# Both latent projections in one block, and the sums of squares of two input projections moved

**Trace summary.** One profiled execution on the slowest core, in us unless ns is written; L12 is line 12 of the kernel. 1 busy time (PEld: TensorE's weight loads), 2 busy tenths in 40 slices (PEclk: granted clock), 3 DMA queues, 4 the chain that ended last, 5 costly groups with the idle time before them and its releaser, 6 DMA issues. The chain is left out here.

```text
span 3488.9 us, 47213 instructions
## 1 busy us (share of the span) xinstructions
PE 3133.0 (90%) x19758; PEld 2321.0 (67%) x19758; DVE 1606.5 (46%) x2310; ACT 939.1 (27%) x1365; POOL 418.8 (12%) x433
## 2 busy tenths in 40 slices
PE   7999879987999999999999988689979987887886
PEld 6778568876788888887777866466658863322232
DVE  5657335454566346644444444466643443111113
ACT  4333222222333223333333321233432211000000
POOL 2221002221000000000000001433201001111110
PEclk9999659998999999999999999799999997999997
DMA  3332331215233433344222224411045548999998
GB/s 125 115 127 97 121 95 28 76 33 184 101 98 98 137 125 97 98 136 143 79 73 85 73 109 166 153 61 61 31 159 195 181 160 322 423 423 424 424 392 341
DMA packets 148855, 555.42 MB, mean 159 GB/s; under 512 B 20672, under 2 KB 53120, under 8 KB 129576
## 3 DMA queue, kind: packets, MB, share of 16 engines
q1 hardware_dynamic: 106720, 426.79, 33.3%
q0 software_dynamic: 36800, 114.37, 8.7%
q10 hardware_dynamic: 5128, 11.30, 0.9%
HBM read 467.28 MB, written 105.02 MB: 164 GB/s over the span
## 5 line engine op out<-in xcount | busy, mean ns | idle before, releaser
L1688 ACT CAST have_w_hi<-have_w_raw 128x1024 fp32r<-128x1024 f32 (+1 forms) x146 | 149.8, 1026 | 493.3 <-PE ff_acc L55 474.5
L53 PE MATMUL ff_acc<-have_x_hi,have_w_hi 128*128 128x512 f32 x704 | 275.1, 391 | 2.0 <-DVE have_w_lo L1828 2.0
L54 PE MATMUL ff_acc<-have_x_lo,have_w_hi 128*128 128x512 f32 x704 | 274.6, 390 | 0.0
L55 PE MATMUL ff_acc<-have_x_hi,have_w_lo 128*128 128x512 f32 x704 | 274.6, 390 | 0.0
L1828 DVE TENSOR_TENSOR have_w_lo<-have_w_raw,have_w_hi 128x1024 fp32r<-128x1024 f32 (+1 forms) x146 | 174.2, 1193 | 151.9 <-ACT have_w_hi L1688 150.9
L53 PE MATMUL ff_acc<-ff_f_hi,have_w_hi 128*128 128x512 f32 x480 | 189.7, 395 | 23.2 <-DVE ff_f_lo L1837 23.2
L53 PE MATMUL in_acc<-in_x_hi,in_w_hi 128*128 128x512 f32 x432 | 175.9, 407 | 16.9 <-DVE in_x_lo L1511 14.9
L55 PE MATMUL ff_acc<-ff_f_hi,have_w_lo 128*128 128x512 f32 x480 | 189.4, 395 | 0.0
L54 PE MATMUL ff_acc<-ff_f_lo,have_w_hi 128*128 128x512 f32 x480 | 187.9, 391 | 0.0
L3622 DVE TENSOR_TENSOR ex_h<-ex_ap,ex_s 128x256 f32<-128x256 f32 x34 | 14.4, 425 | 338.7 <-ACT ex_s L3588 338.7
L54 PE MATMUL in_acc<-in_x_lo,in_w_hi 128*128 128x512 f32 x432 | 170.0, 393 | 0.0
(11 more groups left out here) (629 smaller groups left out, 6700.2 us busy)
## 6 DMA issues: line engine op xcount, KB each, us to landing
wide_b_lo<-in_w SPq DMA_DIRECT2D x24, 2048.0 KB, 39.9
wide_a_lo<-in_ew SPq DMA_DIRECT2D x48, 1024.0 KB, 38.1
wide_a_hi<-in_w SPq DMA_DIRECT2D x24, 2048.0 KB, 35.7
have_w_raw<-in_w_up SPq DMA_DIRECT2D x88, 512.0 KB, 3.5
wide_b_hi<-in_w SPq DMA_DIRECT2D x20, 2048.0 KB, 36.3
wide_w<-in_ew SPq DMA_DIRECT2D x20, 1024.0 KB, 38.0
have_w_raw<-in_w_in SPq DMA_DIRECT2D x37, 512.0 KB, 3.5
have_w_raw<-in_w_down SPq DMA_DIRECT2D x32, 512.0 KB, 3.6
```

The costliest lines, as they stand in the source:

```text
L53: pe.matmul(out, w_hi, x_hi, start=first, stop=False)
L54: pe.matmul(out, w_hi, x_lo, start=False, stop=False)
L55: return pe.matmul(out, w_lo, x_hi, start=False, stop=last)
L1688: nc.scalar.copy(w_hi[:, j % 3, 0:width], w_raw[:, j % 2, 0:width]).then_inc(w_hi_done, 1)
```

**Starting point.**

| | us |
|---|---|
| median of 3 runs | 3486.61 (3483.96 to 3490.53) |
| profiled execution, its own time | 3490.41 |
| its span | 3488.9 |
| TensorE busy | 3133.0 (90%) |
| DVE busy | 1606.5 (46%) |
| ScalarE busy | 939.1 (27%) |
| POOL busy | 418.8 (12%) |
| granted TensorE clock from 39 to 49 us | 0.66 of full speed |
| granted TensorE clock from 1628 to 1652 us | 0.74 of full speed |

**Computes.**

```python
def rmsnorm(x, g):
    xf = x.astype(jnp.float32)
    y = xf * lax.rsqrt(jnp.mean(xf * xf, axis=-1, keepdims=True) + NORM_EPS)
    return y.astype(x.dtype) * g
...
        h = rmsnorm(x, norm1_g[l])
        proj = h @ w_in[l]
...
    q = (rmsnorm_2(c_q, q_norm_g) @ w_uq).reshape(B, S, N_HEADS, QK_DIM)
    kv = (rmsnorm_2(c_kv, kv_norm_g) @ w_ukv).reshape(B, S, N_HEADS, QK_NOPE + V_DIM)
```

**Change tried.** Three places change. In the first `norm_dense_stage` the running sum of squares is made by DVE between its splits instead of by POOL. In the second one the 32 column matmuls are issued halfway through the products of the first two tiles instead of ahead of them. And the two calls of `dense_stage` become one `latent_stage`: 28 output tiles in one block, weights for all of them kept in SBUF and requested four tiles at a time, the first four by POOL's queue and everything else by SyncE's, the columns of the second norm after tile 4 and its spread after tile 10, a ring of four output buffers, and stores issued by SyncE. The columns are made from the two squared tiles directly, by accumulation in PSUM. `dense_stage` is removed.

```diff
@@ -1462,9 +1129,10 @@
                             if k == KT - 1:
                                 mm.then_inc(acc_ready, 1)
             else:
-                columns(0, sq_sum)
-                columns(DT, sum_2).then_inc(ss_ready, 1)
                 for k in range(KT):
+                    if k == KT // 2:
+                        columns(0, sq_sum)
+                        columns(DT, sum_2).then_inc(ss_ready, 1)
                     for j in range(2):
                         mm = products(j, 0, k)
                         if k == KT - 1:
@@ -1510,6 +1178,11 @@
                     dve.wait_ge(x_hi_done, k + 1)
                     nc.vector.scalar_tensor_tensor(out=x_lo[:, k, :], in0=x_raw[:, k % 4, :], scalar=gains[:, k:k + 1], in1=x_hi[:, k, :],
                                                    op0=ALU.mult, op1=ALU.subtract).then_inc(x_split, 1)
+                    if k >= 1:
+                        dve.wait_ge(sq_ready, k + 1)
+                        if k >= 2:
+                            dve.wait_ge(sum_ready, k - 1)
+                        nc.vector.tensor_tensor(sq_sum[:, :], sq[:, 0, :] if k == 1 else sq_sum[:, :], sq[:, k % 3, :], ALU.add).then_inc(sum_ready, 1)
                 low_part(2)
             if inner is not None:
                 dve.wait_ge(rms_ready, 1)
...
 
         @block.gpsimd
         def _(pool):
-            for k in range(1, KT if inner is None else 1):
-                pool.wait_ge(sq_ready, k + 1)
-                if k >= 2:
-                    pool.wait_ge(sum_ready, k - 1)
-                nc.gpsimd.tensor_tensor(sq_sum[:, :], sq[:, 0, :] if k == 1 else sq_sum[:, :], sq[:, k % 3, :], ALU.add).then_inc(sum_ready, 1)
             if inner is not None:
                 pool.wait_ge(rstd_ready, 2)
                 pool.dma_start(inner_rows, rows_f[:, :]).then_inc(f_stored, 16)
...
+def latent_stage(nc, latents, w_q, w_kv, qT, kvT, V, C):
+
+    KT, NQ, NT, TURN, CHUNKS, RING = 2, 12, 28, 3, 7, 4
+    WIDTH = KT * P
+    gains = [VEC["q_norm"], VEC["q_norm"] + 1, VEC["kv_norm"], VEC["kv_norm"] + 1]
+    low_after = {1: 2, 3: 3, 6: 4, 10: 5, 14: 6}
+    SPREAD_AFTER, KV_COLUMNS, KV_RATES, KV_SPREAD = 1, 4, 5, 10
+    with ExitStack() as ctx:
+        sb = lambda n, s, d=F32: ctx.enter_context(nc.sbuf_tensor(f"lt_{n}", s, d))
+        sem = stage_semaphores(nc, ctx, "lt")
+        x_raw, sq = sb("x_raw", [P, 2 * KT, SEQ]), sb("sq", [P, 2 * KT, SEQ])
+        x_hi, x_lo = sb("x_hi", [P, 2 * KT, SEQ], F32R), sb("x_lo", [P, 2 * KT, SEQ], F32R)
+        w_raw = sb("w_raw", [P, NT, WIDTH])
+        w_hi, w_lo = sb("w_hi", [P, NT, WIDTH], F32R), sb("w_lo", [P, NT, WIDTH], F32R)
+        o_buf = sb("o_buf", [P, RING, SEQ])
+        rstd, diag = sb("rstd", [P, 2, SEQ]), sb("diag", [P, 2, DT, P])
...
+        part = lambda t, c: t[:, 4 * c:4 * c + 4, :].rearrange("p t c -> p (t c)")
+        block = ctx.enter_context(nc.Block(no_gpsimd_drain=True))
+
+        def load_weights(eng, c):
+            src = w_q[4 * c:4 * c + 4] if 4 * c < NQ else w_kv[4 * c - NQ:4 * c - NQ + 4]
+            eng.dma_start(w_raw[:, 4 * c:4 * c + 4, :], src.rearrange("t p c -> p t c")).then_inc(w_loaded[c], 16)
+
+        @block.sync
+        def _(sp):
+            for k in range(KT):
+                sp.dma_start(x_raw[:, k, :], latents[k]).then_inc(x_loaded[k], 16)
+            sp.wait_ge(w_loaded[0], 16)
+            load_weights(sp, 1)
+            for k in range(KT, 2 * KT):
+                sp.dma_start(x_raw[:, k, :], latents[k]).then_inc(x_loaded[k], 16)
+            for c in range(2, CHUNKS):
+                load_weights(sp, c)
+            for i in range(NT):
+                sp.wait_ge(acc_free, 2 * i + 2)
+                sp.dma_start(qT[i] if i < NQ else kvT[i - NQ], o_buf[:, i % RING, :]).then_inc(stored[i % RING], 16)
+            for u in range(RING):
+                sp.wait_ge(stored[u], 16 * NT // RING)
+
+        @block.gpsimd
+        def _(pool):
+            load_weights(pool, 0)
+
+        @block.scalar
+        def _(act):
+            def high_part(c):
+                act.wait_ge(w_loaded[c], 16)
+                nc.scalar.copy(part(w_hi, c), part(w_raw, c)).then_inc(w_hi_done, 1)
+
+            def split_and_square(k):
+                act.wait_ge(x_loaded[k], 16)
+                nc.scalar.activation(x_hi[:, k, :], x_raw[:, k, :], ACT.Copy, scale=V[:, gains[k]:gains[k] + 1]).then_inc(x_hi_done, 1)
+                nc.scalar.activation(sq[:, k, :], x_raw[:, k, :], ACT.Square).then_inc(sq_ready, 1)
+
+            def root(s):
+                act.wait_ge(ss_ready, s + 1)
+                nc.scalar.activation(rms[:, s, :], aux[:, 0, 0:DT], ACT.Sqrt, bias=C[:, CONST["eps6"]:CONST["eps6"] + 1],
+                                     scale=1.0 / WIDTH).then_inc(rms_ready, 1)
+
+            def keep_rates(s):
+                act.wait_ge(spread_ready, s + 1)
+                nc.scalar.copy(rstd[:, s, :], aux[:, :, :].rearrange("p a b -> p (a b)")).then_inc(rstd_ready, 1)
+
+            high_part(0)
+            split_and_square(0)
+            split_and_square(1)
+            high_part(1)
+            root(0)
+            split_and_square(2)
+            split_and_square(3)
+            keep_rates(0)
+            high_part(2)
+            high_part(3)
+            root(1)
+            high_part(4)
+            high_part(5)
+            high_part(6)
+            keep_rates(1)
+
+        @block.tensor
+        def _(pe):
+            def products(i, h, k):
+                x, ks, hs = k if i < NQ else KT + k, slice(k * P, (k + 1) * P), slice(h * HALF, (h + 1) * HALF)
+                return split_matmuls(pe, acc[:, (2 * i + h) % (2 * TURN), :], w_hi[:, i, ks], w_lo[:, i, ks], x_hi[:, x, hs], x_lo[:, x, hs],
+                                     k == 0, k == KT - 1)
+
+            def columns(s):
+                pe.wait_ge(sq_ready, KT * (s + 1))
+                if s:
+                    pe.wait_ge(rstd_ready, s)
+                for t in range(DT):
+                    for k in range(KT):
+                        mm = pe.matmul(aux[:, 0, t:t + 1], sq[:, KT * s + k, t * P:(t + 1) * P], ones[:, 0:1], start=k == 0, stop=k == KT - 1,
+                                       skip_group_check=True)
+                mm.then_inc(ss_ready, 1)
+
+            def spread(s):
+                pe.wait_ge(diag_ready, s + 1)
+                for h in range(2):
+                    mm = pe.matmul(aux[:, h, :], ones, diag[:, s, 4 * h:4 * h + 4, :].rearrange("p a b -> p (a b)"), start=True, stop=True)
+                mm.then_inc(spread_ready, 1)
+
+            pe.wait_ge(w_lo_done, 1)
+            for k in range(KT):
+                pe.wait_ge(x_split, k + 1)
+                for i in range(TURN):
+                    for h in range(2):
+                        mm = products(i, h, k)
+                        if k == KT - 1:
+                            mm.then_inc(acc_ready, 1)
+                    if k == 0 and i == TURN - 1:
+                        columns(0)
+                    if k == KT - 1 and i == SPREAD_AFTER:
+                        spread(0)
+            for i in range(TURN, NT):
+                pe.wait_ge(w_lo_done, i // 4 + 1)
+                if i == NQ:
+                    pe.wait_ge(x_split, 2 * KT)
+                for h in range(2):
+                    pe.wait_ge(acc_free, 2 * (i - TURN) + h + 1)
+                    for k in range(KT):
+                        mm = products(i, h, k)
+                    mm.then_inc(acc_ready, 1)
+                if i == KV_COLUMNS:
+                    columns(1)
+                if i == KV_SPREAD:
+                    spread(1)
+
+        @block.vector
+        def _(dve):
+            tt = nc.vector.tensor_tensor
+
+            def low_part(c):
+                dve.wait_ge(w_hi_done, c + 1)
+                tt(part(w_lo, c), part(w_raw, c), part(w_hi, c), ALU.subtract).then_inc(w_lo_done, 1)
+
+            def split(k):
+                dve.wait_ge(x_hi_done, k + 1)
+                nc.vector.scalar_tensor_tensor(out=x_lo[:, k, :], in0=x_raw[:, k, :], scalar=V[:, gains[k]:gains[k] + 1], in1=x_hi[:, k, :],
+                                               op0=ALU.mult, op1=ALU.subtract).then_inc(x_split, 1)
+
+            def rates(s):
+                dve.wait_ge(rms_ready, s + 1)
+                nc.vector.reciprocal(inv[:, s, :], rms[:, s, :]).then_inc(inv_ready, 1)
+                dve.wait_ge(inv_ready, s + 1)
+                tt(diag[:, s, :, :], ident.unsqueeze(1).to_broadcast([P, DT, P]), inv[:, s, :].unsqueeze(2).to_broadcast([P, DT, P]),
+                   ALU.mult).then_inc(diag_ready, 1)
+
+            low_part(0)
+            split(0)
+            split(1)
+            low_part(1)
+            rates(0)
+            split(2)
+            split(3)
+            dve.wait_ge(rstd_ready, 1)
+            for i in range(NT):
+                s = 0 if i < NQ else 1
+                if i == NQ:
+                    dve.wait_ge(rstd_ready, 2)
```

(193 more changed lines are left out.)

**After the run.** The kernel now needs 0.54% less time.

The changed kernel takes 3468.74 us (median of 10 runs, 3453.93 to 3475.12), the kernel before 3485.39 us (median of 10, 3476.18 to 3492.92). The ratio is 0.9946, with a 95% interval of 0.9935 to 0.9957: faster by about 0.5%, which is some 17 us by the medians. The profiled execution has a span of 3465.0 us against 3488.9.

What follows compares the result with a forecast made beforehand. The prediction took TensorE, multiplying or idle for inputs, to set the time in all three places. Gains of 5.7, 3.0 and 19.1 us sum to 27.8 off 3486.6, so 3458.8; predicted 3459 us, range 3453 to 3466.

Steps and rivals of the forecast that it cites:

- First projection: First input projection: no wait for POOL's sums, cheaper columns, products at the raised clock; gain 2.5 + 0.9 + 2.3 = 5.7 us.
- One premise: First projection: DVE has room between its splits, so its sums should be ready when TensorE gets to them.
- Second projection: Second input projection: 32 columns behind four products' worth of raised clock take about 3.9 us instead of 6.95; gain 3.0 us.
- Latent block: Latent projections in one block: TensorE needs 87.5 us instead of 106.6, without the 12.94 us idle stretch; gain 19.1 us.
- First, the columns: Latent projections: the columns were put at 3.9 us within the 87.5 us.
- Third, the start: Latent projections: a start 0.5 us later, since four weight tiles instead of two must land first.
- What might have made it slower: Latent output: stores and weight loads share one queue, 28 tiles take 4.0 us instead of 2.7; 36 us more; slower: chance 0.02.
- That time saved early arrives at the end: All three places: what follows shifts by the same amount, up to the expert stage, whose transfers begin only after the attention.

**Why the forecast had the direction and missed the size.**

The kernel became 17 us faster by the medians; the forecast was 27.8 us and 3459 us, and the measured 3468.74 us lie above the end of its range, 3466. The main cause of the gain is the latent block: with that block alone the kernel took 3475.16 us against 3489.24, and the trace shows 106.2 us from the first to the last latent product become 92.4. Within the block it is mostly the overlap that pays: with the kv latents requested only behind the q products TensorE idled 9.33 us between the two, the stretch took 103.8 us instead of 95.0, and the kernel was back at 3483.64 us. The missing barrier and loop and the deeper buffers together leave 2.4 us of gain there, net of dearer columns. By the traces 11.2 us of the forecast gain are missing; 10.0 of them are in the latent block and 2.0 in the second projection, and 0.7 us of gains elsewhere that it had not counted work the other way.

- **First projection, forecast 5.7 us: right, 5.77 us in the trace.** The reasoning was that TensorE waits for POOL's sums, makes its columns in a stretch of lowered clock and then 12 products at half rate. With the sums made by DVE between its splits the wait is gone, the columns take 1.84 us instead of 2.87, and the 12 products 2.9 us instead of 5.1. One premise held by luck: the forecast said that DVE had room between its splits. In the kernel before it had none to speak of, 0.70 us of idle time ahead of two splits and nothing between the six after them, where an addition takes 1.22 us. The room came from taking the additions off POOL: they had slowed DVE itself, whose splits took 3.29 us beside them and take 1.28 us now. The Trainium skill's page "SBUF — State Buffer", section "SBUF: two separate sides", says that the two share a port pair under a lock, and this trace agrees in direction: both engines' instructions were longer while both ran, DVE's by 2.0 us and POOL's by 0.7.
- **Second projection, forecast 3.0 us: 1.04 us.** The reasoning was that columns issued behind products would run at the raised clock, 3.9 us instead of 6.95; they took 3.63. The failed step is that the forecast put the products themselves at nothing: 14 of them now ran at the lower level at the start and 8 more behind the 32 single-column records, 22 in place of 11. Eleven more at 0.20 us each are 2.2 us of the 3.3 that the columns gave. Split into two runs of 16 records with six products between, the same columns were followed by none at the lower level, and the stretch fell by 1.6 us more.
- **Latent block, forecast 19.1 us from the first product's start to the last's, with a start 0.5 us later counted in: 9.1 us (11.26 less 2.13).** That the idle time between the two projections and the second start go away was right; three terms of the sum were mis-sized. First, the columns: the forecast put 1.95 us on each norm, the price of 8 column matmuls in the kernel before, whose 16 records it had counted as 16 columns. The new code accumulates over two squared tiles, so it has 16 matmuls (32 records), and they took 4.83 and 3.63 us: 4.6 us too little. This was in the diff to be read. Second, the clock behind them: ten products behind the first run took 4.4 us and nine behind the second 3.7 us, where 0.23 us each makes 2.3 and 2.0: 3.8 us that the forecast did not have. With DVE adding the two tiles first, and so 8 column matmuls for each norm, both went, and the stretch took 86.7 us, close to the 87.0 that the forecast had put on it. Third, the start: four weight tiles requested together with the latents took 6.1 us to land, and TensorE began 2.1 us later, not 0.5. In two other kernels with the same block the stretch was 2.5 us shorter, so part of the miss comes and goes with the clock from one execution to the next.
- **What might have made it slower, stores behind weight loads on one queue: did not happen.** TensorE's only wait inside the block is one of 0.5 us, for the first eviction. No row gave the 4.0 us a tile at which the forecast priced this, and no run showed it.
- **That time saved early arrives at the end: held.** The forecast was that what follows a changed stage starts earlier by what the stage saved. The stretches with unchanged code differ by -1.33 and -5.98 us between the two profiled executions, no loss in either; the second varied by 8 us among kernels with the same code there.

How the 2.1 us later start could be had back, by asking for fewer weights first, was not tried.

**What to carry to other kernels.**

Count the instructions of a term from the new code, not from the old row that looks like it, and check how many records one of them makes in the trace: here a norm that sums over two tiles by accumulation has twice the column matmuls of one that sums first. Price work of few columns on TensorE twice, by its own time and by what follows it at the lower clock; here runs of 16 records with products between them cost nothing behind them, where runs of 32 did. When two stages with their own load, split and norm follow each other, the second one's preparation under the first one's products can win back most of the idle time between them, here 8.9 us of TensorE's time by the trace and 13 us by the medians.

**What the runs showed of the hardware.**

A run of 32 records of one column each, begun at the full clock, took 3.6 to 4.8 us and was followed by some 7 to 10 products at the lower level in 9 of the 10 runs in the traces of these kernels; the fall came within the run once (the one of 4.83 us) and otherwise within five products behind it. The exception, in the kernel with the late kv latents, was followed by 12 products at full rate. A run of 16 records straight behind products, 1.84 to 2.12 us long, was followed by none in all ten. Behind an idle wait of 2.5 us, in two kernels, a run of 16 took 2.87 and 2.53 us, and 11 and 12 products at the lower level followed. So the fall is likely behind a run of 32 and not certain, and what in the run brings it about stays open. TensorE's products stood at two spacings only, 0.43 and 0.23 us, apart from the first of a run and the one at the change; the Trainium skill's page "TensorE: Matmul & The Clock Gate", section "Part 1: The HAM clock gate", has the same two levels, 1.2 and 2.4 GHz.

The number of products at the lower level after an idle start was not constant either: 11 to 14 in the second projection, among four kernels with the same code at that start, and 7 to 13 in the latent block, among five. The same page and section say that this number varies from run to run, and the traces agree.

POOL and DVE slowed each other: an f32 addition of 1024 elements per partition took POOL 2.52 us when it began ahead of DVE's split, and 3.14 to 3.21 us among DVE's splits; DVE's split took 1.28 us alone and 3.29 us on average beside POOL's additions. One of each came every 3.2 to 3.3 us, less than the 3.8 us of 1.28 and 2.52 one after the other.
